# Two decoder layers with mixers and experts: the order of VectorE's, ScalarE's and GpSimd's work in the mixers, and of the last turned product in each expert

## The chip, the cores and the metric

The kernel runs on one core of a Trainium2 chip. Its engines are TensorE (PE, matrix products), VectorE (DVE), ScalarE (ACT), GpSimd (POOL) and SyncE (SP), which here only issues loads of weights. The metric is the device time of one execution in microseconds (us), the median of several. Each engine runs its own instructions in their written order and waits for semaphores of the others.

## The reference

Two layers for 256 prompt tokens and 8 sample tokens (264 columns in all). Every layer: RMSNorm, one input projection, three parallel branches, one output projection, residual; then RMSNorm and SwiGLU, dense in layer 0, and top 2 of 8 experts in layer 1.

```
u = h @ w_in;  xa, ga, xb, zb, xc, gc = split(u)
a     = xa * sigmoid(ga);  a = causal_dwconv(a, 31 taps)        # branch A, "wide taps"
a_out = silu(group_layernorm(a))                               # mean, subtract, square, mean, root, reciprocal
cb    = silu(causal_dwconv(xb, 4 taps));  q, k from cb, v from xb
hb    = mLSTM(q, k, v, gates)                                   # branch B: scores, numerators / denominators
b_out = sigmoid(zb) * (head_layernorm(hb) + skip * cb)
xcv   = causal_dwconv(xc, 4 taps);  hc = rglru(xcv)             # branch C: a scan over positions
c_out = hc * gelu(gc)
x     = x + concat(a_out, b_out, c_out) @ w_out
# experts: for e in 8: out += combine_e * ((silu(h @ gate_e) * (h @ up_e)) @ down_e)
```
The samples' matrix states are updated too (state = decay * state + key x value), and all new states are stored.

## The kernel before

Every weight matrix is streamed in units of up to 128 x 2048 numbers (six buffers, `raw`). To keep float32 precision each unit is split: ScalarE writes the high part (`whi`, three buffers; `hi(u)`, line 838, and `expert_hi`, line 1026), VectorE the low part (`low`, six buffers; `split_low`, line 317). The activations are split in the same way (`nhi`/`nlo`, `ehi`/`elo`, `fhi`/`flo`). A product is three matmuls: high x high, high x low, low x high (lines 464 to 466 for dense groups, 731 to 733 and 745 to 747 for experts). `used` counts the units that TensorE is done with; `expert_hi` of a unit waits until the unit three before it is used, and until its weights have landed.

An expert has 18 units, 0 to 17: gate and up products into the hidden layer (0 to 7 and 10 to 13), down products (8, 9, then 14, 15, then 16, 17). Hidden values are computed in three groups. For each, ScalarE takes silu of the gate part (`sgm`), VectorE multiplies (`product`, line 1640), TensorE turns the result (`turn_hidden`, line 753), ScalarE copies the turned rows as `fhi` (`f_high`, line 1080), and VectorE writes `flo` (`f_low`, line 1645). The last group (group 2, 384 wide) is turned between units 14 and 15, and TensorE needs its `fhi` and `flo` for units 16 and 17. Behind it TensorE turns the gathered token rows of the next expert; ScalarE and VectorE take them as `ehi` (line 1033) and `elo` (line 1535).

The mixers of a layer (`mixers(l)` on TensorE, `layer(l)` on the others) are one written order for each engine. VectorE does the 31 wide taps of branch A in two parts (`TAPS`, `conv_a_taps`, line 1295; one instruction for each tap and half of the channels), since it waits for others at two places. GpSimd writes the samples' value rows (`value_rows`, line 1776) over kT and qT, and branch A's product with the reciprocal (line 1773). TensorE computes the numerators (line 604 and following) in banks 4 to 7, then the third input group (`group(20 * l + 3)`, units 6 and 7 of the layer), turns the heads back (line 617), computes the prompt's state (line 625) and the samples' outer products (line 639), and starts the output product (units 8 and 9) when all sample states (`cs_new`, line 1462) are done.

Of the kernel before, what the change touches and what calls it, by code (L numbers as in the profile page):

```python
# [22 lines left out]
P = 128  # L23
# [7 lines left out]
H = 4  # L31
# [93 lines left out]
TAPS = (0, 20, 31)  # L125
# [3 lines left out]
def build(nc, a, out):  # L129
    ctx = ExitStack()  # L130
    with ctx:
# [278 lines left out]
        def _(pe):  # L410
# [231 lines left out]
            def mixers(l):  # L642
                mixer_gates(l)
                mixer_products(l)
                mixer_broadcast(l)
                mixer_keys_turned(l)
                sample_queries(l, (0, 1, 2))
                mixer_values_turned(l)
                mixer_scores(l)
                sample_queries(l, (3,))  # L650
                lna(l, 0)
                lna(l, 1)
                mixer_numerator(l)
                group(20 * l + 3, nhi, nlo)
                mixer_turn_back(l)
                mixer_prompt_state(l)
                mixer_samples(l)

                pe.wait_ge(S["y_hi"], 3 * l + 2)
                pe.wait_ge(S["y_lo"], 3 * l + 2)  # L660
                pe.wait_ge(S["cs_new"], 12 * (l + 1))
                group(20 * l + 4, nhi, nlo, (0,))
# [154 lines left out]
        def _(act):  # L817
# [50 lines left out]
            def layer(l):  # L868
# [87 lines left out]
                act.wait_ge(S["nq_ps"], 2 * l + 2)  # L956
                act.activation(nq[:, 3, :], ps[0:NB, 7, 0:P + 1], ACT.Copy).then_inc(S["nq_out"], 1)
                hi(U + 7)
                act.wait_ge(S["gg_in"], l + 1)
                act.activation(gg[:, :, :], gg[:, :, :], ACT.Gelu_apprx_tanh).then_inc(S["gg_done"], 1)  # L960
# [3 lines left out]
                act.activation(sga[:, :, :], ac[:, :, :], ACT.Square).then_inc(S["lna_sq"], 1)  # L964
                act.wait_ge(S["lna_ps"], 2 * (l + 1))
# [9 lines left out]
                hi(U + 8)  # L975
                for h in range(H):
                    last = act.activation(cb[:, h, :], cb[:, h, :], ACT.Copy, scale=B_(l, 6, h))
                last.then_inc(S["sk_done"], 1)
                act.wait_ge(S["lna_done"], l + 1)
# [6 lines left out]
                hi(U + 9)  # L986
                act.wait_ge(S["rg_done"], l + 1)
                act.activation(nhi[:, 6:8, :], gg[:, :, :], ACT.Copy).then_inc(S["y_hi"], 1)
                act.wait_ge(free[0], freed(20 * l + 3))
                act.activation(vT[:, :, :], vT[:, :, :], ACT.Sigmoid).then_inc(S["sz_done"], 1)  # L990
                act.wait_ge(S["cp_ps"], l + 1)
                act.activation(Cp[:, :, :], ps[:, 0:4, 0:P + 1], ACT.Copy).then_inc(S["cp_out"], 1)
                act.wait_ge(S["yb_done"], l + 1)
                act.activation(nhi[:, 2:6, :], cb[:, :, :], ACT.Copy).then_inc(S["y_hi"], 1)
                hi(U + 10)
# [68 lines left out]
            def expert(it):  # L1064
                first = isinstance(it, int) and it == 0

                def h_(c):
                    if not (first and c < 3):
                        expert_hi(it, c)

                def silu(g, c):
                    act.wait_ge(used, it * NU + ND + c + 1)
                    if not (first and g == 0):
                        act.wait_ge(S["hm_done"], it * 3 + g)
                    act.activation(sgm[:, 0:FGW[g]], bank(2 * (g % 2), FGW[g]), ACT.Silu).then_inc(S["sgm_done"], 1)
# [12 lines left out]
                h_(5)  # L1088
                if not first:
                    y_store(it)  # L1090
                for c in range(6, 9):
                    h_(c)
                f_high(0, 6)
                h_(9)
                silu(1, 5)
                for c in range(10, 15):
                    h_(c)
                f_high(1, 7)
                silu(2, 11)
                h_(15)  # L1100
                h_(16)
                f_high(2, 2)
                h_(17)
                if not first:
                    act.wait_ge(S["y_out"], it * 16)
                take_turned(it + 1)
# [25 lines left out]
        def _(dve):  # L1132
            steps = [0]

            def step(ins):
                steps[0] += 1
                ins.then_inc(S["dve_step"], 1)
# [114 lines left out]
            def layer(l):  # L1252
# [87 lines left out]
                step(dve.tensor_tensor(ix[:, :, :], ix[:, :, :], xcv[:, :, :], ALU.mult))  # L1340
                dve.wait_ge(S["rg_act"], 4 * (l + 1))
# [3 lines left out]
                conv_a_taps(1)  # L1345
                dve.wait_ge(S["E_done"], l + 1)
                dve.tensor_copy(gcol[:, :, :], E[:, :, :].rearrange("p h (c k) -> p h c k", k=P)[:, :, 1:3, P - 1]).then_inc(S["gcol_done"], 1)
                dve.wait_ge(S["gcol_done"], l + 1)
                for h in range(H):
                    dve.wait_ge(S["s_ps"], 4 * l + h + 1)  # L1350
                    last = dve.tensor_tensor(E[:, h, :], E[:, h, :], ps[:, h, 0:384], ALU.mult)
                last.then_inc(S["P_done"], 1)
                dve.wait_ge(S["lna_ps"], 2 * l + 1)
                dve.tensor_tensor(ac[:, :, :], ac[:, :, :], ps[:, 4:6, 0:T], ALU.subtract).then_inc(S["lna_xm"], 1)

# [7 lines left out]
                step(dve.tensor_tensor(gk[:, 2, :], gk[:, 2, :], gs[:, :], ALU.mult))  # L1363
                lo(U + 7)
# [8 lines left out]

                dve.wait_ge(S["rg_sqrt"], l + 1)
                step(dve.tensor_tensor(ix[:, :, :], ix[:, :, :], tmp, ALU.mult))
                settle()
                h0 = prm[:, PC0:PEND].rearrange("p (i l r) -> p i l r", i=2, l=2)[:, :, l, 8:16]
                step(dve.tensor_tensor(xcv[:, :, TP:T], ra[:, :, TP:T], h0, ALU.mult))
                for i in range(2):
                    step(dve.tensor_tensor_scan(xcv[:, i, 0:TP], ra[:, i, 0:TP], ix[:, i, 0:TP], 0.0, ALU.mult, ALU.add))  # L1380
                settle(2)
                step(dve.tensor_tensor(xcv[:, :, TP:T], xcv[:, :, TP:T], ix[:, :, TP:T], ALU.add))
                settle()
                dve.wait_ge(S["gg_done"], l + 1)
                dve.tensor_tensor(gg[:, :, :], gg[:, :, :], xcv[:, :, :], ALU.mult).then_inc(S["rg_done"], 1)
                dve.wait_ge(S["lna_rt"], l + 1)
                dve.reciprocal(sga[:, :, :], sga[:, :, :]).then_inc(S["lna_inv"], 1)
# [50 lines left out]
                lo(U + 8)  # L1438
# [29 lines left out]
                dve.tensor_tensor(nlo[:, 2:6, :], cb[:, :, :], nhi[:, 2:6, :].bitcast(F32), ALU.subtract).then_inc(S["y_lo"], 1)  # L1468
                lo(U + 9)
                sample_states(4, 12)  # L1470
# [157 lines left out]
            def expert(it):  # L1628
# [32 lines left out]
                l_(15)  # L1661
                l_(16)
                f_low(2, 2)
# [32 lines left out]
        def _(pool):  # L1696
# [39 lines left out]
            def layer(l):  # L1736
# [29 lines left out]
                pool.wait_ge(S["P_done"], l + 1)  # L1766
# [4 lines left out]

# [157 lines left out]
```

## Time and profile before

| what | value |
|---|---|
| median of 3 runs | 992.15 us (989.92 to 992.47) |
| profiled execution, its own time | 992.45 us |
| its span | 990.6 us |
| TensorE, busy | 894.7 us (90%) |
| VectorE, busy | 728.9 us (74%) |
| ScalarE, busy | 540.8 us (55%) |
| GpSimd, busy | 62.8 us (6%) |
| granted TensorE clock, mean | 0.931 |

The span is the time from the first to the last instruction; what lies around it is 1.85 us. Busy is the time in which an engine executed an instruction. The two mixers lie at about 60 to 146 us and 420 to 507 us, the experts at about 560 to 958 us.

### The profile page before, as it was taken

The numbers are of one execution on the slowest core, as the hardware profiler recorded it, in microseconds if no ns is written. First come the engines' busy times: TensorE is split into PE (matmuls) and PEld (weight loads), VectorE is DVE, ScalarE is ACT, GpSimd is POOL, SyncE is SP. The second block draws the span as 40 slices with busy tenths as digits, with TensorE's granted clock in tenths as the row PEclk, the third lists the DMA queues.
The fourth block names the chain that finished last, engine by engine and source line by source line (L and its number), as shares of the span: only waits on it lengthen the run. The fifth ranks groups of instructions, "written<-read, shape, count | busy, mean of one in ns | idle before, by whom it ended". The sixth has DMA issues, their size and how long they took to land.

```text
span 990.6 us, 14166 instructions
## 1 busy us (share of the span) xinstructions
PE 894.7 (90%) x5391; PEld 793.6 (80%) x5391; DVE 728.9 (74%) x965; ACT 540.8 (55%) x560; POOL 62.8 (6%) x104
## 2 busy tenths in 40 slices
PE   4998889899999999997898699999999999999960
PEld 4986759899999999975776688888888878887850
DVE  4877983466556446958865688888888888888856
ACT  5327442534434335157502578777777777777740
POOL 2000233000000000011030200000000000000011
PEclk9999769899999999998969599999999999999985
DMA  8820118975536546510234299999999999999933
GB/s 331 336 84 1 46 71 338 420 286 173 187 110 234 191 171 246 216 44 1 86 139 149 88 345 353 396 353 401 356 378 382 381 346 380 367 385 357 395 113 123
DMA packets 40145, 241.70 MB, mean 244 GB/s; under 512 B 5048, under 2 KB 5400, under 8 KB 19344
## 3 DMA queue, kind: packets, MB, share of 16 engines
q1 hardware_dynamic: 32576, 208.53, 55.7%
q0 software_dynamic: 5936, 27.19, 7.0%
q10 hardware_dynamic: 1584, 5.30, 1.3%
q8 instruction: 34, 0.56, 0.2%
q14 instruction: 15, 0.12, 0.0%
HBM read 215.54 MB, written 26.04 MB: 244 GB/s over the span
## 4 chain that ended last, share of the span: by engine, by line
PE 77%; DVE 13%; ACT 6%; issue 2%; DMA 2%; POOLq 0%; ACTq 0%; DVEq 0%; POOL 0%
PE ps L464 11%; PE ps L465 11%; PE ps L466 11%; PE ps L731 8%; PE ps L733 8%; PE ps L732 8%; PE ps L745 3%; PE ps L747 3%; PE ps L746 3%; DVE low L317 3%; DVE ac L1295 2%; PE ps L639 1%; PE ps L479 1%; ACT whi L1026 1%; PE ps L415 1%
## 5 line engine op out<-in xcount | busy, mean ns | idle before, releaser
L317 DVE TENSOR_TENSOR low<-raw,whi 128x2048 fp32r<-128x2048 f32 (+2 forms) x204 | 432.6, 2131 | 117.5 <-ACT whi L838 61.4
L1026 ACT ACTIVATE whi<-raw 128x2048 fp32r<-128x2048 f32 (+1 forms) x144 | 254.9, 1775 | 84.5 <-PE ps L733 35.1
L464 PE MATMUL ps<-nhi,whi 128*128 128x264 f32 x736 | 215.2, 292 | 18.7 <-DVE low L317 13.2
L465 PE MATMUL ps<-nlo,whi 128*128 128x264 f32 x736 | 213.4, 290 | 0.0
L466 PE MATMUL ps<-nhi,low 128*128 128x264 f32 x736 | 212.5, 289 | 0.0
L838 ACT ACTIVATE whi<-raw 128x2048 fp32r<-128x2048 f32 (+1 forms) x60 | 109.4, 1826 | 157.0 <-PE ps L466 155.9
L464 PEld LDWEIGHTS ps<-nhi,whi 128*128 128x128 f32 x736 | 143.2, 195 | 20.3 <-issue 20.2
L731 PE MATMUL ps<-whi,ehi 128*128 128x512 f32 (+1 forms) x384 | 145.6, 379 | 5.9 <-issue 3.5
L733 PE MATMUL ps<-whi,elo 128*128 128x512 f32 (+1 forms) x384 | 143.5, 374 | 0.0
L465 PEld LDWEIGHTS ps<-nlo,whi 128*128 128x128 f32 x736 | 143.1, 194 | 0.1
L732 PE MATMUL ps<-low,ehi 128*128 128x512 f32 (+1 forms) x384 | 143.0, 372 | 0.0
L466 PEld LDWEIGHTS ps<-nhi,low 128*128 128x128 f32 x736 | 142.6, 194 | 0.0
L731 PEld LDWEIGHTS ps<-whi,ehi 128*128 128x128 f32 x384 | 72.5, 189 | 19.6 <-issue 9.2
L733 PEld LDWEIGHTS ps<-whi,elo 128*128 128x128 f32 x384 | 72.4, 188 | 10.5
L732 PEld LDWEIGHTS ps<-low,ehi 128*128 128x128 f32 x384 | 72.6, 189 | 9.8
L745 PE MATMUL ps<-whi,fhi 128*128 128x512 f32 x176 | 69.8, 397 | 7.0 <-DVE flo L1645 7.0
L747 PE MATMUL ps<-whi,flo 128*128 128x512 f32 x176 | 68.7, 390 | 0.0
L746 PE MATMUL ps<-low,fhi 128*128 128x512 f32 x176 | 68.6, 390 | 0.0
L464 PE MATMUL ps<-hhi,whi 128*128 128x264 f32 x176 | 50.1, 285 | 0.0
L465 PE MATMUL ps<-hlo,whi 128*128 128x264 f32 x176 | 50.1, 284 | 0.0
L466 PE MATMUL ps<-hhi,low 128*128 128x264 f32 x176 | 50.0, 284 | 0.0
L1295 DVE SCALAR_TENSOR_TENSOR ac<-apad,prm,ac 128x256 f32<-128x256 f32 x120 | 47.8, 475 | 0.0
(355 smaller groups left out, 1102.8 us busy)
## 6 DMA issues: line engine op xcount, KB each, us to landing
raw<-in_w_experts SPq DMA_DIRECT2D x104, 1024.0 KB, 7.0
raw<-in_w_dense SPq DMA_DIRECT2D x54, 1024.0 KB, 4.8
raw<-in_w_experts SPq DMA_DIRECT2D x32, 768.0 KB, 6.5
xs<-zero POOLq DMA_DIRECT2D x5, 2560.0 KB, 29.3
Cs<-in_state_c POOLq DMA_DIRECT2D x2, 2064.0 KB, 11.3
out_new_s<-Cs POOLq DMA_DIRECT2D x2, 2064.0 KB, 7.4
xe<-xs SPq DMA_DIRECT2D x8, 512.0 KB, 8.6
raw<-in_w_experts SPq DMA_DIRECT2D x8, 512.0 KB, 6.4
```

Source lines behind the costliest of these rows:

```text
L317: return engine.tensor_tensor(low[:, u % NRAW, part], raw[:, u % NRAW, part], whi[:, u % NHI, part].bitcast(F32), ALU.subtract)
L464: pe.matmul(o, hi[:, k, c], xhi[:, kx, :], start=first, stop=False)
L465: pe.matmul(o, hi[:, k, c], xlo[:, kx, :], start=False, stop=False)
L466: last = pe.matmul(o, lo[:, k, c], xhi[:, kx, :], start=False, stop=end)
L731: pe.matmul(bank(b, w), ehi[:, k0 + k, :], hi[:, k, :], start=(k0 + k == 0), stop=False)
L732: pe.matmul(bank(b, w), ehi[:, k0 + k, :], lo[:, k, :], start=False, stop=False)
L733: last = pe.matmul(bank(b, w), elo[:, k0 + k, :], hi[:, k, :], start=False, stop=(k0 + k == KT - 1))
L745: pe.matmul(bank(4 + half), fh, hi[:, k, s], start=(t == 0), stop=False)
L746: pe.matmul(bank(4 + half), fh, lo[:, k, s], start=False, stop=False)
L747: last = pe.matmul(bank(4 + half), fl, hi[:, k, s], start=False, stop=(t == 10))
L838: act.activation(whi[:, u % NHI, 0:n], raw[:, u % NRAW, 0:n], ACT.Copy).then_inc(hi_done, 1)
L1026: act.activation(whi[:, c % NHI, 0:kt * w], raw[:, c % NRAW, 0:kt * w], ACT.Copy).then_inc(hi_done, 1)
```

## The change

In the experts: the copy of the last turned product (`f_high(2, 2)`) stands ahead of `h_(16)` on ScalarE, and `f_low(2, 2)` ahead of `l_(16)` on VectorE.

In both mixers:
- `TAPS`: taps 0 to 25 instead of 0 to 19 in the first part, so 12 more instructions there and 10 instead of 22 in the second; the second part stands ahead of the wait for `rg_act`.
- VectorE: the small products with `qk` stand ahead of the products of E with the scores; the scan of branch C behind branch A's subtraction of the mean, ahead of the low part of unit 7 and the products with `nq`; the reciprocal of branch A and the product of branch C with the gate behind the normalised heads; the low part of unit 8 behind the first sample states.
- ScalarE: both roots and the square ahead of the high part of unit 7 and the last copy of `nq`; gelu behind the root of the heads; the sigmoid of z and the copy of the prompt's state ahead of branch A's silu; the high parts of units 8 and 9 behind all three high parts of the branches.
- TensorE: the first mean of branch A ahead of the last head's sample queries.
- GpSimd: the value rows wait for `num_ps` (numerators done) instead of `P_done`.

```diff
-TAPS = (0, 20, 31)
+TAPS = (0, 26, 31)
# TensorE
                 mixer_scores(l)
+                lna(l, 0)
                 sample_queries(l, (3,))
-                lna(l, 0)
                 lna(l, 1)
# ScalarE, mixers
-                act.wait_ge(S["nq_ps"], 2 * l + 2)
-                act.activation(nq[:, 3, :], ps[0:NB, 7, 0:P + 1], ACT.Copy).then_inc(S["nq_out"], 1)
-                hi(U + 7)
-                act.wait_ge(S["gg_in"], l + 1)
-                act.activation(gg[:, :, :], gg[:, :, :], ACT.Gelu_apprx_tanh).then_inc(S["gg_done"], 1)
                 act.wait_ge(S["rg_dve"], l + 1)
                 act.activation(tmp, tmp, ACT.Sqrt).then_inc(S["rg_sqrt"], 1)
                 act.wait_ge(S["lna_xm"], l + 1)
                 act.activation(sga[:, :, :], ac[:, :, :], ACT.Square).then_inc(S["lna_sq"], 1)
+                hi(U + 7)
+                act.wait_ge(S["nq_ps"], 2 * l + 2)
+                act.activation(nq[:, 3, :], ps[0:NB, 7, 0:P + 1], ACT.Copy).then_inc(S["nq_out"], 1)
...
-                hi(U + 8)
+                act.wait_ge(S["gg_in"], l + 1)
+                act.activation(gg[:, :, :], gg[:, :, :], ACT.Gelu_apprx_tanh).then_inc(S["gg_done"], 1)
# ScalarE, experts
                 silu(2, 11)
                 h_(15)
+                f_high(2, 2)
                 h_(16)
-                f_high(2, 2)
                 h_(17)
# VectorE, mixers
                 step(dve.tensor_tensor(ix[:, :, :], ix[:, :, :], xcv[:, :, :], ALU.mult))
+                conv_a_taps(1)
                 dve.wait_ge(S["rg_act"], 4 * (l + 1))
                 step(dve.tensor_tensor(sq, ra[:, :, :], ra[:, :, :], ALU.mult))
                 settle()
                 dve.scalar_tensor_tensor(tmp, sq, 1.0, tmp, ALU.add, ALU.mult).then_inc(S["rg_dve"], 1)
-                conv_a_taps(1)
...
-                dve.wait_ge(S["gg_done"], l + 1)
-                dve.tensor_tensor(gg[:, :, :], gg[:, :, :], xcv[:, :, :], ALU.mult).then_inc(S["rg_done"], 1)
-                dve.wait_ge(S["lna_rt"], l + 1)
-                dve.reciprocal(sga[:, :, :], sga[:, :, :]).then_inc(S["lna_inv"], 1)
...
                 last.then_inc(S["h_norm"], 1)
-                lo(U + 8)
+                dve.wait_ge(S["lna_rt"], l + 1)
+                dve.reciprocal(sga[:, :, :], sga[:, :, :]).then_inc(S["lna_inv"], 1)
+                dve.wait_ge(S["gg_done"], l + 1)
+                dve.tensor_tensor(gg[:, :, :], gg[:, :, :], xcv[:, :, :], ALU.mult).then_inc(S["rg_done"], 1)
...
+                lo(U + 8)
+                sample_states(4, 8)
                 lo(U + 9)
-                sample_states(4, 12)
+                sample_states(8, 12)
# VectorE, experts
                 l_(15)
+                f_low(2, 2)
                 l_(16)
-                f_low(2, 2)
                 l_(17)
# GpSimd
-                pool.wait_ge(S["P_done"], l + 1)
+                pool.wait_ge(S["num_ps"], l + 1)
```

ScalarE's instructions in the tail of an expert, units 15 to 17, as a difference (`raw_in3` to `raw_in5` are the landed weights of units 15 to 17, `fT_ps` says that the product is turned):

```order
 L1025 REGISTER_ALU [waits raw_in3]
 L1026 ACTIVATE whi<-raw 128x2048 [waits unit_used]
+L1078 REGISTER_ALU
+L1080 ACTIVATE fhi<-ps 128x384 [waits fT_ps]
 L1025 REGISTER_ALU [waits raw_in4]
 L1026 ACTIVATE whi<-raw 128x2048 [waits unit_used]
-L1078 REGISTER_ALU
-L1080 ACTIVATE fhi<-ps 128x384 [waits fT_ps]
 L1025 REGISTER_ALU [waits raw_in5]
 L1026 ACTIVATE whi<-raw 128x1024 [waits unit_used]
```
The copy of the turned product moved ahead of the high part of unit 16.

VectorE's instructions in the same tail, before:

```order
L1640 TENSOR_TENSOR hm<-sgm,ps 128x384 [waits fT_ps,unit_used,sgm_done]
L1491 REGISTER_ALU
L317 TENSOR_TENSOR low<-raw,whi 128x2048 [waits hi_done]
L1491 REGISTER_ALU
L317 TENSOR_TENSOR low<-raw,whi 128x2048 [waits hi_done]
L1645 TENSOR_TENSOR flo<-ps,fhi 128x384 [waits fhi_done]
L1491 REGISTER_ALU
L317 TENSOR_TENSOR low<-raw,whi 128x1024 [waits hi_done]
```
and now, with line numbers one less:

```order
L1639 TENSOR_TENSOR hm<-sgm,ps 128x384 [waits fT_ps,unit_used,sgm_done]
L1490 REGISTER_ALU
L317 TENSOR_TENSOR low<-raw,whi 128x2048 [waits hi_done]
L1644 TENSOR_TENSOR flo<-ps,fhi 128x384 [waits fhi_done]
L1490 REGISTER_ALU
L317 TENSOR_TENSOR low<-raw,whi 128x2048 [waits hi_done]
L1490 REGISTER_ALU
L317 TENSOR_TENSOR low<-raw,whi 128x1024 [waits hi_done]
```
The low part of the turned product moved ahead of the low part of unit 16.

VectorE's instructions around the normalised heads of a mixer (E), before (`sga` is branch A's root, `gg` the gate of branch C, `vT` holds z):

```order
L1385 TENSOR_TENSOR gg<-gg,xcv 128x528 [waits gg_done,dve_step]
L1387 RECIPROCAL sga<-sga 128x528 [waits lna_rt]
L1409 SCALAR_TENSOR_TENSOR inv<-Cp,cols 8x4 [waits num_ps,dve_step,pads]
...
L1434 TENSOR_SCALAR E<-Cp,mv,hr 8x128 x4
L317 TENSOR_TENSOR low<-raw,whi 128x2048 [waits hi_done]
L1171 TENSOR_TENSOR vT<-ps,rstd 128x1056 [waits v_out,unit_used]
```
and now:

```order
L1380 SCALAR_TENSOR_TENSOR Cp<-v,gk,Cp 8x129 [waits dve_step] x3
L1402 SCALAR_TENSOR_TENSOR inv<-Cp,cols 8x4 [waits num_ps,dve_step,pads]
...
L1427 TENSOR_SCALAR E<-Cp,mv,hr 8x128 x4
L1432 RECIPROCAL sga<-sga 128x528 [waits lna_rt]
L1434 TENSOR_TENSOR gg<-gg,xcv 128x528 [waits gg_done]
L1171 TENSOR_TENSOR vT<-ps,rstd 128x1056 [waits v_out,unit_used]
```
The reciprocal and the product moved behind the heads, and the low part of unit 8 left this place.

## Rows read from the trace of the kernel before

**Rows 1.** The page's first part, busy time, share of the span, instructions

```profile
PE 894.7 (90%) x5391; PEld 793.6 (80%) x5391; DVE 728.9 (74%) x965; ACT 540.8 (55%) x560; POOL 62.8 (6%) x104
```

**Rows 2.** One stretch of experts: us, busy (x instructions), clock, DMA share

```profile
663.00:712.00 49.00, 47.86 (x230) 40.57 (x229) 43.10 (x33) 37.60 (x34) 0.00 (x0) 1.00 0.97 378
```

**Rows 3.** TensorE's waits, experts: who for whom, us, times, longest

```profile
PE ps L745 <- DVE flo L1645: 7.0, 8, 1.4
PE ps L731 <- DVE low L317: 2.4, 7, 0.3
```

**Rows 4.** Order of time, ScalarE, tail: start, us, instruction, count, idle before

```profile
700.87 1.92 ACT L1026 ACTIVATE whi<-raw 128x2048 fp32r<-128x2048 f32 x1 [0.68 <-DMA raw<-in_w_experts]
704.15 0.49 ACT L1080 ACTIVATE fhi<-ps 128x384 fp32r<-128x384 f32 x1 [1.36 <-PE ps L753]
704.54 1.05 ACT L1026 ACTIVATE whi<-raw 128x1024 fp32r<-128x1024 f32 x1
705.49 2.16 ACT L1033 ACTIVATE ehi<-ps,prm 128x128 fp32r<-128x128 f32 x8
707.78 1.92 ACT L1026 ACTIVATE whi<-raw 128x2048 fp32r<-128x2048 f32 x1
```

**Rows 5.** The same for VectorE

```profile
705.23 0.55 DVE L1645 TENSOR_TENSOR flo<-ps,fhi 128x384 fp32r<-128x384 f32 x1
705.70 1.21 DVE L317 TENSOR_TENSOR low<-raw,whi 128x1024 fp32r<-128x1024 f32 x1
706.83 2.15 DVE L1535 SCALAR_TENSOR_TENSOR elo<-ps,prm,ehi 128x128 fp32r<-128x128 f32 x8
709.73 2.29 DVE L317 TENSOR_TENSOR low<-raw,whi 128x2048 fp32r<-128x2048 f32 x1 [0.75 <-ACT whi L1026]
```

**Rows 6.** The same for TensorE

```profile
703.63 0.49 PE L753 MATMUL ps<-ident,hm 128*128 128x128 f32 x3
...
707.58 0.39 PE L745 MATMUL ps<-whi,fhi 128*128 128x512 f32 x1
...
712.17 0.47 PE L731 MATMUL ps<-whi,ehi 128*128 128x512 f32 x1 [0.35 <-DVE low L317]
```

**Rows 7.** Order of time, VectorE, the first mixer

```profile
68.10 0.71 DVE L1171 TENSOR_TENSOR gg<-ps,rstd 128x528 f32<-128x528 f32 x1 [5.58 <-PE ps L466]
...
88.75 0.71 DVE L1342 TENSOR_TENSOR wq<-ra 128x528 f32<-128x528 f32 x1 [3.97 <-ACT ra L935]
...
90.12 8.79 DVE L1295 SCALAR_TENSOR_TENSOR ac<-apad,prm,ac 128x256 f32<-128x256 f32 x22
...
101.50 1.64 DVE L1359 TENSOR_TENSOR qk<-qk,ident 8x32 f32<-8x32 f32 x1
...
111.76 3.44 DVE L1387 RECIPROCAL sga<-sga 128x528 f32<-128x528 f32 x1
...
126.17 1.24 DVE L1171 TENSOR_TENSOR vT<-ps,rstd 128x1056 f32<-128x1056 f32 x1
...
132.41 0.70 DVE L1451 TENSOR_TENSOR nlo<-ac,nhi 128x528 fp32r<-128x528 f32 x1
```

**Rows 8.** TensorE, the first mixer

```profile
94.81 1.94 PE L574 MATMUL ps<-Cs,Qm 128*8 128x129 f32 x16
...
106.18 2.09 PE L604 MATMUL ps<-v,E 128*128 128x129 f32 x8 [0.70 <-ACT sga L966]
...
110.58 0.39 PE L608 MATMUL ps<-v,E 128*128 128x129 f32 x2
...
146.43 0.56 PE L464 MATMUL ps<-nhi,whi 128*128 128x264 f32 x1 [0.85 <-issue]
```

**Rows 9.** GpSimd, the first mixer

```profile
101.19 1.90 POOL L1776 TENSOR_TENSOR kT<-v,gsm 8x1032 f32<-8x1032 f32 x1 [11.64 <-issue]
```

**Rows 10.** ScalarE, the first mixer

```profile
128.76 1.28 ACT L990 ACT_TABLE_LOAD   x1
130.05 1.08 ACT L990 ACTIVATE vT<-vT 128x1056 f32<-128x1056 f32 x1
```

More of the change, by code:

```diff
@@ L978, in layer @@
                 last.then_inc(S["sk_done"], 1)
+                act.wait_ge(free[0], freed(20 * l + 3))
+                act.activation(vT[:, :, :], vT[:, :, :], ACT.Sigmoid).then_inc(S["sz_done"], 1)
+                act.wait_ge(S["cp_ps"], l + 1)
+                act.activation(Cp[:, :, :], ps[:, 0:4, 0:P + 1], ACT.Copy).then_inc(S["cp_out"], 1)
                 act.wait_ge(S["lna_done"], l + 1)
@@ L985, in layer @@
                 act.activation(nhi[:, 0:2, :], ac[:, :, :], ACT.Copy).then_inc(S["y_hi"], 1)
-                hi(U + 9)
                 act.wait_ge(S["rg_done"], l + 1)
                 act.activation(nhi[:, 6:8, :], gg[:, :, :], ACT.Copy).then_inc(S["y_hi"], 1)
[L989 to L992, printed above, removed]
                 act.wait_ge(S["yb_done"], l + 1)
                 act.activation(nhi[:, 2:6, :], cb[:, :, :], ACT.Copy).then_inc(S["y_hi"], 1)
+                hi(U + 8)
+                hi(U + 9)
                 hi(U + 10)
@@ L1344, in layer @@
                 dve.scalar_tensor_tensor(tmp, sq, 1.0, tmp, ALU.add, ALU.mult).then_inc(S["rg_dve"], 1)
-                conv_a_taps(1)
                 dve.wait_ge(S["E_done"], l + 1)
                 dve.tensor_copy(gcol[:, :, :], E[:, :, :].rearrange("p h (c k) -> p h c k", k=P)[:, :, 1:3, P - 1]).then_inc(S["gcol_done"], 1)
[L1348 to L1354, printed above, removed]
                 dve.wait_ge(S["nq_out"], 2 * l + 1)
@@ L1363, in layer @@
                 step(dve.tensor_tensor(gk[:, 2, :], gk[:, 2, :], gs[:, :], ALU.mult))
+                dve.wait_ge(S["gcol_done"], l + 1)
+                for h in range(H):
+                    dve.wait_ge(S["s_ps"], 4 * l + h + 1)
+                    last = dve.tensor_tensor(E[:, h, :], E[:, h, :], ps[:, h, 0:384], ALU.mult)
+                last.then_inc(S["P_done"], 1)
+                dve.wait_ge(S["lna_ps"], 2 * l + 1)
+                dve.tensor_tensor(ac[:, :, :], ac[:, :, :], ps[:, 4:6, 0:T], ALU.subtract).then_inc(S["lna_xm"], 1)
+                dve.wait_ge(S["rg_sqrt"], l + 1)
+                step(dve.tensor_tensor(ix[:, :, :], ix[:, :, :], tmp, ALU.mult))
+                settle()
+                h0 = prm[:, PC0:PEND].rearrange("p (i l r) -> p i l r", i=2, l=2)[:, :, l, 8:16]
+                step(dve.tensor_tensor(xcv[:, :, TP:T], ra[:, :, TP:T], h0, ALU.mult))
+                for i in range(2):
+                    step(dve.tensor_tensor_scan(xcv[:, i, 0:TP], ra[:, i, 0:TP], ix[:, i, 0:TP], 0.0, ALU.mult, ALU.add))
+                settle(2)
+                step(dve.tensor_tensor(xcv[:, :, TP:T], xcv[:, :, TP:T], ix[:, :, TP:T], ALU.add))
                 lo(U + 7)
@@ L1372, in layer @@
                     step(dve.scalar_tensor_tensor(nq[:, h, :], v1[0:NB, 2, h, :], gk[:, 2, h:h + 1], nq[:, h, :], ALU.mult, ALU.add))
[L1374 to L1383, printed above, removed]
-                dve.wait_ge(S["gg_done"], l + 1)
-                dve.tensor_tensor(gg[:, :, :], gg[:, :, :], xcv[:, :, :], ALU.mult).then_inc(S["rg_done"], 1)
-                dve.wait_ge(S["lna_rt"], l + 1)
-                dve.reciprocal(sga[:, :, :], sga[:, :, :]).then_inc(S["lna_inv"], 1)
                 ht = E[:, :, :].rearrange("p h c -> p (h c)").rearrange("p (t c) -> p t c", t=3)
```

## The prediction

> **What bounds the kernel now.** I read four views. The page's first part says that TensorE is busy for 90% of the span [rows 1], so whatever delays it is lost, and another engine's time counts only where TensorE waits for it. The table of stretches [rows 2] takes one expert's round (49 us): TensorE busy 47.9 us at a granted clock of 1.00, the DMA engines at 0.97. Both are near full, so the waits must say who sets the pace. The list of waits over the eight experts [rows 3] names only VectorE's low parts: 7.0 us in eight waits for flo and 2.4 us in seven for low. No wait of TensorE for a transfer is in it. So a round is TensorE's own work plus 1.2 us, and each microsecond by which a low part comes late is a microsecond of the kernel, eight times over. The third view is the order of time in one expert's tail [rows 4 to 6], the fourth the first layer's mixer [rows 7 to 10]; there the engines hand over to one another and TensorE waits.
>
> **The change part by part: the experts.** Unit n is a slot of weights; ScalarE makes its high part, VectorE its low part, TensorE needs both. Before, ScalarE makes the high part of unit 16 and then copies the last turned product (fhi); VectorE makes low 16 and then flo. Now fhi stands ahead of high 16 and flo ahead of low 16. fhi can't start before TensorE has turned the product. In the expert shown the turns start at 703.63 and end at 704.12 [rows 6], and fhi starts at 704.15, after 1.36 us of idle time [rows 4]. High 16 ran in that gap, at 700.87. Behind the new order it can't.
>
> I count from T = 704.12, the end of the turns. fhi takes 0.49 us, overlapping its successor by 0.10, so high 16 starts at T+0.42 and, at 1.92 us [rows 4], ends at T+2.34. Low 16 takes 2.29 us (the full-size row in [rows 5]) and ends at T+4.7. TensorE starts about 0.15 us after a low part ends: in [rows 5, 6] one ends at 709.73+2.29 = 712.02, and the product starts at 712.17. So unit 16's product starts at T+4.84. Today it starts at 707.58 = T+3.46 [rows 6]: a new wait of **1.38 us**. Nothing is gained for it: flo now starts at 705.23 and ends at 705.78 [rows 5], 1.8 us before TensorE wants it.
>
> What is late next: high 17 (1.05) ends at T+3.3, the eight ehi copies (2.16) at T+5.4, the next expert's high 0 (1.92) at T+7.4 [rows 4]. On VectorE low 17 (1.21) follows low 16 and ends at T+5.8, elo (2.15) at T+7.9, the next low 0 (2.29) at T+10.1 [rows 5]. TensorE, after its own stall, is done with units 16 and 17 at T+4.84+4.2 = T+9.0 (18 matmuls; in [rows 6] from 707.58 to 0.35 us before 712.17) and waits until T+10.2. Before, it began the next expert at 712.17 = T+8.05 [rows 6]. So a boundary between experts costs **2.2 us**, of which 1.38 is in the tail. The second unit of the next expert isn't late: high 1 needs unit 16 done (T+7.6), low 1 ends at T+12.3, and TensorE wants it at T+13.0. Seven boundaries and one last tail: 7 x 2.17 + 1.38 = 16.6 us.
>
> Against this stands what TensorE gives up elsewhere. Part of the 7.0 us [rows 3] comes from high parts that wait for a late transfer, as the 0.68 us in [rows 4]. With longer rounds the transfers have more time. Bounds are 0 and the whole 7.0; the longest single wait is 1.4 and the mean 0.9, so most is the ordinary handover, and I take 1.5. Experts: **+15.1 us**.
>
> **The mixers.** Twelve more wide taps at 8.79/22 = 0.40 us [rows 7] are 4.8 us in a pause of 5.58 us [rows 7]: nothing. (Were the pause shorter, each would cost 0.4.) The ten that are left (4.0 us) go into the pause of 3.97 before the product for the recurrence [rows 7]: nothing again. With that the 8.79 us of taps leave the path to the mean of branch A, but not all comes back, since the scores end only at 94.8 and the mean now follows them where queries of 1.94 us stood [rows 8]. From mean to numerators I keep the old durations, with the queries inside: numerators start at about 101.1 rather than 106.18 and end near 105.7 rather than 110.7 [rows 8].
>
> VectorE's first division then starts at 105.7. Today it starts behind the reciprocal of branch A, at 111.76+3.44 = 115.2 [rows 7]; that reciprocal and a product are moved behind the normalised heads. It is 9.5 us ahead. It is given back in three steps.
> (a) To the scaling of z (vT, 126.17 [rows 7]) come the reciprocal and the product, 4.1 us together, minus the low part of 2.2 us that left; and GpSimd's value rows. They now start with the numerators' end, the moment VectorE divides. Today they run from 101.19, 1.90 us each [rows 9], and a product of VectorE's of 8x32 took 1.64 us beside them [rows 7]. The bounds are 0 and two such blocks, 3.8 us; I take one, 1.9. Sum 3.8.
> (b) From there to branch A's low part (nlo<-ac, 132.41, so 6.2 us now [rows 7]): silu of branch A moves behind the copy of the prompt's state. The chain is scaling 1.2 [rows 7], TensorE's state products 3.5, copy 0.6, table load 1.28 [rows 10], silu 1.1 and high part 0.6 (each as in the same view of the first mixer, small rows that aren't shown), and a value row of 1.9 [rows 9] half in the way: 9.4 us. Lost 3.2. This is a new wait of VectorE's, about 4 us long.
> (c) From there to the output product (146.43 [rows 8]) the low part of unit 8 is added (2.2), some waits of 0.6 close: lost 1.6.
> Sum 3.8 + 3.2 + 1.6 = 8.6 against 9.5: the output product starts 0.9 us earlier. The second layer has the same chain; no row here separates it, and I take 1.0. Mixers: **-1.9 us**, from -6 (no block) to +2 (two blocks).
>
> On the block the Trainium skill (SBUF — State Buffer, "Who interferes with whom") says that a VectorE instruction with two inputs in SBUF and a GpSimd instruction that reads SBUF shut each other out for a whole instruction. The 8x32 product has two such inputs, and its 1.64 us end as the first value row does: the trace agrees. By that rule only the first two small divisions can be caught, so the bounds stay as they are.
> The Trainium skill (ScalarE: Activation LUTs, "What ACT_TABLE_LOAD costs") gives a switch of tables 1.38 us of draining on top of the 1.28 of the load. In [rows 10] the next activation starts 0.01 us after the load's end, so the trace doesn't show it. By the rule step (b) would cost 1.4 us more in each layer.
>
> **The sum.** +15.1 - 1.9 = +13.2 us on the profiled execution's own 992.45 us: 1005.7. The median of the three runs is 0.3 us lower, so 1005.4.
>
> **The rivals.**
> A: each expert pays only the 1.38 us; the next one's start is not late, because ScalarE makes its high 0 during TensorE's stall. For it: ScalarE sits idle for 1.36 us in the tail [rows 4] and has room. Against: VectorE has no gap from low 16 to low 0 in my count. 8 x 1.38 = 11.0, less 1.5 and 1.9: 7.6 us, so 999.8.
> B, the other side: the transfers set the round. If the 0.97 of [rows 2] is what ends it, TensorE's new wait lies inside time that it would have lost to late units, and the tail costs nothing. The 7.0 us of flo waits would have to shrink as much as the new waits grow; that covers 7.0 of 16.6 at the most as [rows 3] stands, and only a TensorE that runs ahead of its data would give the rest. In that case the mixers' gain is left, with value rows that don't collide (-5.7 us): 986.5. It decides from where TensorE's idle time per round is over 2.2 us; the rows give 1.2.
> C: the mixers lose: both value rows block the divisions (+1.9 a layer) and the tables cost more than the row says (+1.4 a layer). +6.6 us on the forecast: 1012.0.
> D: the new order does nothing in the experts, because high 16 already waits past the turns for its slot or its weights. In [rows 4] it starts 3.3 us before fhi, so this needs another behaviour in the other seven. Then 990.3.
>
> **How the numbers follow.** Forecast 0.76, A 0.11, B 0.03, C 0.06, D 0.04. The forecast's own range is 1001 to 1009. Opened towards A, and with the whole 7.0 us given back, it becomes 999.5 to 1010. What this kernel's runs can tell from no change is about 0.3%, 3 us. Slower by more: forecast, A and C, 0.93. Faster by more: B and part of D, 0.04. The rest, 0.03, is D within 3 us.
>
> **What would show it.** In each expert a wait of TensorE of about 1.4 us for low at unit 16's product, and 1.1 to 1.2 us for low at the next expert's start instead of 0.35. Rounds of 51 us instead of 48.9. Fewer waits of ScalarE for transfers. In the mixers: numerators near 101, VectorE idle about 4 us before branch A's low part, one value row beside the first divisions, the output product at 145 to 146. The prediction is wrong if rounds stay under 50 us, if high 16 starts before fhi all the same, or if the mixers move by more than 3 us each.

## The result and the profile after

| | before | after |
|---|---|---|
| median of 5 runs | 991.21 us (989.63 to 992.47) | 1001.75 us (1000.99 to 1003.33) |
| profiled execution: own time, span | 992.45, 990.6 us | 1001.1, 999.3 us |
| mean granted clock | 0.931 | 0.940 |

The ratio is 1.0103, with a 95% interval of 1.0083 to 1.0124: the change costs about 10 us. The page's first part, to be read beside [rows 1]:

```profile
PE 890.3 (89%) x5391; PEld 787.3 (79%) x5391; DVE 730.9 (73%) x965; ACT 539.0 (54%) x560; POOL 65.5 (7%) x104
```

TensorE is busy for 4.4 us less in a span that is 8.7 us longer. So 13 us of new idle time stand somewhere, and other products got cheaper. The list of TensorE's waits over the eight experts, after (for whom, us in total, times, longest), beside [rows 3]:

```profile
PE ps L745 <- DVE low L317: 9.4, 8, 1.2
PE ps L731 <- DVE low L317: 7.4, 7, 1.1
PE ps L745 <- DVE flo L1644: 5.1, 9, 0.6
```

The first row is new: eight waits of 1.18 us. The second was 2.4 us for seven and is 7.4. The third was 7.0 and is 5.1. Together 21.9 us against 9.4.

To find the rest I cut both spans at the same instructions of TensorE: each layer's first scores and first output product, the first product of the first expert, and the end of the last product.

| stretch | before | after | difference | predicted |
|---|---|---|---|---|
| start to the scores, layer 0 | 92.00 | 92.55 | +0.55 | 0 |
| scores to output product, layer 0 | 54.43 | 52.06 | -2.37 | -0.9 |
| output product to layer 1's scores | 305.72 | 303.66 | -2.06 | 0 |
| scores to output product, layer 1 | 55.07 | 51.55 | -3.52 | -1.0 |
| output product to the first expert | 57.03 | 56.03 | -1.00 | 0 |
| the eight experts | 393.73 | 409.81 | +16.08 | +15.1 |
| behind them | 32.62 | 33.64 | +1.02 | 0 |
| sum | 990.6 | 999.3 | +8.7 | +13.2 |

Layer 1's scores start at 452.15 us before and at 448.27 after. The other ends of these stretches that the rows ahead of the prediction don't have, TensorE in order of time (start, us, instruction, count, idle before), before:

```profile
92.00 0.70 PE L583 MATMUL ps<-qT,kT 128*128 128x256 f32 x2
...
507.22 0.56 PE L464 MATMUL ps<-nhi,whi 128*128 128x264 f32 x1 [0.85 <-issue]
...
564.25 0.77 PE L731 MATMUL ps<-whi,ehi 128*128 128x512 f32 x1 [3.47 <-issue]
...
957.59 0.39 PE L747 MATMUL ps<-whi,flo 128*128 128x512 f32 x1
```

And after:

```profile
92.55 0.70 PE L583 MATMUL ps<-qT,kT 128*128 128x256 f32 x2
...
144.61 0.56 PE L464 MATMUL ps<-nhi,whi 128*128 128x264 f32 x1 [2.22 <-issue]
...
499.82 0.56 PE L464 MATMUL ps<-nhi,whi 128*128 128x264 f32 x1 [2.22 <-issue]
...
555.85 0.76 PE L731 MATMUL ps<-whi,ehi 128*128 128x512 f32 x1 [3.48 <-issue]
...
965.27 0.39 PE L747 MATMUL ps<-whi,flo 128*128 128x512 f32 x1
```

The experts cost about what was forecast. All that lies ahead of them gave 8.4 us where 1.9 were forecast. Not all of this is the change's: the stretch from the output product to layer 1's scores takes 303.1 to 303.3 us in three of the test kernels below that have the old mixers, and 305.78 in one that has new ones, so its 2.06 us are a difference between single executions. What the change did is in the two stretches from scores to output product, 5.9 us together. In the three test kernels with the old mixers these two take 109.8 to 110.8 us (109.5 in the trace of before), in the changed kernel 103.6 and in its mixers' part alone 103.1, so 5.9 to 7.7 us less. The tail of one expert after the change, ScalarE, beside [rows 4]:

```profile
701.04 0.49 ACT L1080 ACTIVATE fhi<-ps 128x384 fp32r<-128x384 f32 x1 [3.96 <-PE ps L753]
```

VectorE in it, beside [rows 5]:

```profile
701.57 0.56 DVE L1644 TENSOR_TENSOR flo<-ps,fhi 128x384 fp32r<-128x384 f32 x1 [1.56 <-ACT fhi L1080]
703.37 3.43 DVE L317 TENSOR_TENSOR low<-raw,whi 128x2048 fp32r<-128x2048 f32 x2 [1.25 <-ACT whi L1026]
```

TensorE in it, beside [rows 6]:

```profile
700.52 0.49 PE L753 MATMUL ps<-ident,hm 128*128 128x128 f32 x3
...
705.81 0.47 PE L745 MATMUL ps<-whi,fhi 128*128 128x512 f32 x1 [1.18 <-DVE low L317]
...
711.22 0.47 PE L731 MATMUL ps<-whi,ehi 128*128 128x512 f32 x1 [1.06 <-DVE low L317]
```

The turns end at 701.01. Unit 16's product starts 4.80 us later (4.84 forecast), the next expert 10.21 us later (10.2 forecast). The first distance is the same, to 0.01 us, in all eight tails of this kernel, the second at all seven boundaries; before they were 3.46 to 3.48 and 8.05 to 8.07. ScalarE stood idle for 3.96 us in front of fhi, VectorE for 1.56 and then 1.25 us, and TensorE paid for it twice.

### The profile page after: what moved, and what is told of

It reads as the page before. It is cut to its first block, busy times and chain, and to the rows that moved or that the text cites. A ratio compares the mean times of both kernels' runs of the same rounds, so it can differ in the third digit from the quotient of the medians.

```text
span 999.3 us, 14164 instructions
## 1 busy us (share of the span) xinstructions
PE 890.3 (89%) x5391; PEld 787.3 (79%) x5391; DVE 730.9 (73%) x965; ACT 539.0 (54%) x560; POOL 65.5 (7%) x104
## 4 chain that ended last, share of the span: by engine, by line
PE 38%; DVE 9%; issue 3%; ACT 2%; DMA 1%; DVEq 0%; POOLq 0%; ACTq 0%; POOL 0%
PE ps L731 8%; PE ps L733 8%; PE ps L732 8%; DVE low L317 3%; PE ps L745 3%; PE ps L747 2%; PE ps L746 2%; ACT whi L1026 2%; DVE elo L1534 1%; PE ps L753 1%; PE ps L464 1%; PE ps L465 1%; PE ps L466 1%; DVE xtok L1680 1%; PE ps L801 1%
## 5 line engine op out<-in xcount | busy, mean ns | idle before, releaser
L731 PEld LDWEIGHTS ps<-whi,ehi 128*128 128x128 f32 x384 | 72.8, 189 | 24.2 <-ACT whi L1026 10.2
L745 PE MATMUL ps<-whi,fhi 128*128 128x512 f32 x176 | 70.7, 402 | 14.6 <-DVE low L317 9.4
L745 PEld LDWEIGHTS ps<-whi,fhi 128*128 128x128 f32 x176 | 33.0, 188 | 27.0 <-issue 13.3
```

Source lines behind the costliest of these rows:

```text
L731: pe.matmul(bank(b, w), ehi[:, k0 + k, :], hi[:, k, :], start=(k0 + k == 0), stop=False)
L745: pe.matmul(bank(4 + half), fh, hi[:, k, s], start=(t == 0), stop=False)
```

## Experiments

Each kernel's time stands beside that of the kernel before in the same session: 992.12 us for the first four tests, 991.46 for the last four.

### The mixers' part alone

The changed kernel with these two orders put back:

```diff
                 h_(15)
-                f_high(2, 2)
                 h_(16)
+                f_high(2, 2)
...
                 l_(15)
-                f_low(2, 2)
                 l_(16)
+                f_low(2, 2)
```

> The change without its expert part. Theory (two independent parts: the mixers give about 4 us in all, the experts' tail takes about 12): the time falls below the kernel before by 3 to 5 us, 986 to 988 against 991, and a round of an expert is 49 us again, with 0.35 us of wait for low at its start and none at unit 16. Rival (the mixers' earlier end moves the transfers and costs the experts something): no gain over before, with rounds above 49.5 us.

Measured 984.96 us against 992.12: ratio 0.9932 (0.9917 to 0.9948), so -6.7 us. The waits in the experts are back at 7.2 us for flo and 2.4 for low. The size of the mixers' gain was forecast too small, here as in the prediction.

### The experts' part alone

The kernel before, with the orders of the experts changed (the same four lines the other way round).

> The kernel before with only the expert part of the change. Theory: +12 to +13 us (1003 to 1004), the mixers' places in time unchanged, a wait of 1.2 us for low at unit 16 eight times and of 1.1 us at a round's start seven times. Rival (part of the loss seen with the whole change comes from the mixers or from run to run): less than 9 us.

Measured 1007.13 us: ratio 1.0144 (1.0123 to 1.0166), +14.3 us. The waits:

```profile
PE ps L745 <- DVE low L317: 9.4, 8, 1.2
PE ps L745 <- DVE flo L1645: 8.1, 10, 1.4
PE ps L731 <- DVE low L317: 7.4, 7, 1.1
```

The two rows for low are those of the whole change to the tenth. The interval runs from 12.2 to 16.5 us: the prediction's +15.1 lies well inside it, and the expected 12 to 13, taken from the list of waits alone, at its lower end. The waits for flo are 8.1 us here, more than before's 7.0. The parts add up to +7.6 us where the whole costs +10.2; the intervals (about 2 us each way) don't rule out that they simply add.

### VectorE's half and ScalarE's half of the experts' part

The first kernel is before with only this changed:

```diff
                 l_(15)
+                f_low(2, 2)
                 l_(16)
-                f_low(2, 2)
```

> The kernel before, with only VectorE's flo moved ahead of low 16; ScalarE keeps high 16 ahead of fhi. Theory (the loss comes from ScalarE: high 16 stands behind a copy that waits for the turns): here high 16 is early, low 16 ends about 3.4 us behind the turns' end, TensorE waits 0.0 to 0.2 us at unit 16 and about 1 us longer than before at a round's start; +4 to +7 us. Rival (VectorE's wait for fhi is the cost in itself): as much as both moves together, +12 us or more.

Measured 998.11 us against 991.46: ratio 1.0070 (1.0049 to 1.0091), +6.7 us. The waits of TensorE:

```profile
PE ps L731 <- DVE low L317: 7.5, 7, 1.1
PE ps L745 <- DVE flo L1645: 6.4, 9, 1.4
```

No wait for low 16 is left, since high 16 was ready: unit 16's product starts 3.46 to 3.48 us behind the turns, as before. The wait for the next expert's first low part is at 1.1 us, and that expert starts 0.8 us later than before, 8.87 us behind the turns instead of 8.05. VectorE in one tail shows why: it stood still in front of flo with high 16 long made.

```profile
704.62 0.56 DVE L1645 TENSOR_TENSOR flo<-ps,fhi 128x384 fp32r<-128x384 f32 x1 [1.58 <-ACT fhi L1080]
705.09 3.42 DVE L317 TENSOR_TENSOR low<-raw,whi 128x2048 fp32r<-128x2048 f32 x2
```

The second is before with only this changed:

```diff
                 h_(15)
+                f_high(2, 2)
                 h_(16)
-                f_high(2, 2)
```

> The kernel before, with only ScalarE's fhi moved ahead of high 16; VectorE keeps low 16 ahead of flo. Theory (high 16 late, and flo now behind the late low 16): TensorE waits for flo, 1.6 to 1.8 us at unit 16, and 1.5 us at a round's start; 2.6 us a round, +15 to +20 us, more than the two moves together. Rival (VectorE's order decides): under +6 us.

Measured 1014.81 us: ratio 1.0232 (1.0211 to 1.0254) and +23.4 us by the medians, above the expected range. The waits for flo are now 22.4 us, 14.6 of them at unit 16, eight waits of 1.6 to 1.9 us, near the expected 1.6 to 1.8. The next expert starts 2.6 us later than before at five of the seven boundaries, as expected, and 3.2 us later at two; where the rest of the excess comes from wasn't traced. VectorE in one tail is:

```profile
710.38 2.29 DVE L317 TENSOR_TENSOR low<-raw,whi 128x2048 fp32r<-128x2048 f32 x1 [3.37 <-ACT whi L1026]
712.59 0.55 DVE L1645 TENSOR_TENSOR flo<-ps,fhi 128x384 fp32r<-128x384 f32 x1
```

So the two orders cost at different places. The late unit 16 comes from ScalarE's order alone: high 16 is late, and VectorE's low 16 with it (3.37 us idle). The late start of the next expert comes with either. VectorE's new order costs 6.7 us by itself, but beside ScalarE's it takes 9 us off, because flo then goes into that idle time.

### The value rows held back further

The mixers' part alone, with GpSimd's first value rows behind the normalised heads:

```diff
-                pool.wait_ge(S["num_ps"], l + 1)
+                pool.wait_ge(S["h_norm"], l + 1)
```

> The mixers' part alone, with GpSimd's value rows waiting for the normalised heads (h_norm) instead of the numerators. Theory (the first value rows hold back VectorE's two small divisions, 1.70 and 1.85 us, on the path): those two take 0.1 and 0.16 us, everything behind them comes about 3.4 us earlier in each layer, 5 to 7 us less than the mixers alone. Rival (the path goes over TensorE's third input group, whose end at about 115 us is near the heads' 116): less than 2 us in a layer, the rest lost in a wait of VectorE for TensorE.

VectorE's first divisions in the mixers' part alone, and below them GpSimd's first value row in the same kernel (the second follows at 103.10):

```profile
101.45 1.70 DVE L1402 SCALAR_TENSOR_TENSOR inv<-Cp,cols 8x4 f32<-8x4 f32 x1
103.18 1.84 DVE L1404 TENSOR_TENSOR inv<-inv,Cp 8x4 f32<-8x4 f32 x1
```

```profile
101.08 2.05 POOL L1774 TENSOR_TENSOR kT<-v,gsm 8x1032 f32<-8x1032 f32 x1 [12.81 <-issue]
```

With the rows held back, VectorE:

```profile
102.87 0.15 DVE L1402 SCALAR_TENSOR_TENSOR inv<-Cp,cols 8x4 f32<-8x4 f32 x1
...
111.75 3.43 DVE L1432 RECIPROCAL sga<-sga 128x528 f32<-128x528 f32 x1
115.12 2.54 DVE L1434 TENSOR_TENSOR gg<-gg,xcv 128x528 f32<-128x528 f32 x1
```

Both value rows collide with a division, 1.70 + 1.84 us instead of 0.15 + 0.15: 3.2 us a layer. Held back, GpSimd's list collides with the gate product instead (2.54 us here, 0.63 in the kernel above): the second value row runs until 115.83 and branch A's product right behind it until 117.08, and the gate product, begun at 115.12, ends 0.6 us after that. From VectorE's low part of unit 7 to the output product the first layer takes 43.19 us against 44.51, 1.3 us less; from scores to output product the second layer takes 0.9 less. Measured 982.2 us (ratio 0.9902) against 984.96 for the mixers' part, a little more than these two and less than the expected 5 to 7; the intervals of the two overlap (0.9879 to 0.9925 here), so the times alone don't settle it, the rows do.

The Trainium skill (SBUF — State Buffer, "Who interferes with whom") says that a VectorE instruction with two inputs in SBUF and a GpSimd instruction that reads SBUF exclude each other for a whole instruction, and that one with at most one input there isn't touched outside VectorE's two-port modes. The traces agree on both: two-input divisions of 8x4 numbers took 1.70 and 1.84 us, the reciprocal, with one input, kept its 3.43 us beside two value rows, and in the kernel before a reduction of 8x32 numbers with one input took 0.17 us beside the second value row, between two products of 1.64 and 1.60 us.

### The taps alone

Before, with `TAPS` changed and the second part ahead of `rg_act`, and none of the other orders:

```diff
-TAPS = (0, 20, 31)
+TAPS = (0, 26, 31)
...
+                conv_a_taps(1)
                 dve.wait_ge(S["rg_act"], 4 * (l + 1))
...
-                conv_a_taps(1)
```

> The kernel before with only the taps moved: 26 in the first part, the other 10 instructions ahead of the wait for rg_act. Theory (the 8.8 us of taps stood on the path to the scores' products and the mean, but ScalarE's order between them keeps some): VectorE's products with the scores start near 93 instead of 99, and the output products come 3 to 6 us earlier per layer, so 6 to 12 us off the time. Rival (the taps are hidden by ScalarE's high part of unit 7 and the gelu and root behind it, which end at 102.7 anyway): under 3 us in all.

Measured 984.99 us: ratio 0.9937 (0.9912 to 0.9962), -6.2 us, the same as the whole mixers' part as far as the intervals tell. TensorE in the first mixer:

```profile
90.24 0.70 PE L583 MATMUL ps<-qT,kT 128*128 128x256 f32 x2 [0.83 <-ACT E L946]
...
101.59 2.13 PE L594 MATMUL ps<-sga,gmean 128*128 128x264 f32 x4 [5.51 <-ACT sga L964]
...
104.42 2.09 PE L604 MATMUL ps<-v,E 128*128 128x129 f32 x8 [0.70 <-ACT sga L966]
...
141.35 0.56 PE L464 MATMUL ps<-nhi,whi 128*128 128x264 f32 x1 [0.85 <-issue]
```

From scores to numerators it takes 14.18 us, exactly as before; the whole mixers' part takes 7.69. Yet scores to output product takes 51.11 here and 51.54 there. In layer 1 it is 51.10 and 51.55. So the early numerators of the whole mixers' part were worth nothing in the end. My reading is that VectorE's list of work sets this stretch, and that the gain is the 8.8 us of taps that left it, less the waits that it has now; no run tests this by itself, and none separates the other orders of the mixers' part from one another.

### Silu ahead of the state's copy, then the gate product further back

The first is the kernel with the value rows held back, and ScalarE's silu and high part of branch A ahead of the copy of the prompt's state:

```diff
                 act.activation(vT[:, :, :], vT[:, :, :], ACT.Sigmoid).then_inc(S["sz_done"], 1)
-                act.wait_ge(S["cp_ps"], l + 1)
-                act.activation(Cp[:, :, :], ps[:, 0:4, 0:P + 1], ACT.Copy).then_inc(S["cp_out"], 1)
...
                 act.activation(nhi[:, 0:2, :], ac[:, :, :], ACT.Copy).then_inc(S["y_hi"], 1)
+                act.wait_ge(S["cp_ps"], l + 1)
+                act.activation(Cp[:, :, :], ps[:, 0:4, 0:P + 1], ACT.Copy).then_inc(S["cp_out"], 1)
```

> The mixers alone with late value rows, and in addition branch A's silu and its high part ahead of the copy of the prompt's state on ScalarE. Theory (VectorE idles 4.7 us before nlo<-ac because silu stands behind a copy that waits for TensorE's state products): that pause shrinks to 1.5 us or less, and the output product starts 2 to 3 us earlier per layer: 976 to 979. Rival (the samples' chain of outer products, value rows and state updates sets the end anyway, and it starts with the copy): no gain, or a loss of 0.5 us per layer, since the copy comes later.

Measured 977.33 us: ratio 0.9853 (0.9824 to 0.9883), in the expected range. VectorE's wait before branch A's low part:

```profile
123.45 0.71 DVE L1448 TENSOR_TENSOR nlo<-ac,nhi 128x528 fp32r<-128x528 f32 x1 [1.35 <-ACT nhi L986]
```

It was 4.74 us in the two kernels that it builds on. Of the 3.4 us saved 1.9 come back in four short waits behind it, three of them for TensorE's outer products, which now end later than VectorE wants them. From scores to output product the layers are 1.1 and 1.5 us shorter, not 2 to 3. The second moves VectorE's gate product away from GpSimd's work as well:

```diff
-                dve.wait_ge(S["gg_done"], l + 1)
-                dve.tensor_tensor(gg[:, :, :], gg[:, :, :], xcv[:, :, :], ALU.mult).then_inc(S["rg_done"], 1)
...
                 for h in range(H):
                     step(dve.scalar_tensor_tensor(cb[:, h, :], bank(4 + h, T), B_(l, 5, h), cb[:, h, :], ALU.mult, ALU.add))
+                dve.wait_ge(S["gg_done"], l + 1)
+                dve.tensor_tensor(gg[:, :, :], gg[:, :, :], xcv[:, :, :], ALU.mult).then_inc(S["rg_done"], 1)
```

> As the last one, and branch C's gate product on VectorE behind the four skip products. Theory (this product met GpSimd's branch A product and took 2.54 instead of 0.63 us ahead of the scaling of z): the scaling starts 2.5 us earlier, the output product 1.5 to 2.5 us earlier per layer: 972 to 976. Rival (the end is set by silu, which waits for GpSimd's product at 117.1): under 1 us per layer.

Measured 971.52 us against 991.46: ratio 0.9816 (0.9789 to 0.9843). It beats both kernels, before by 18 us by the ratio (15.6 to 20.9), and lies just under the expected range. VectorE in the first mixer; TensorE's output product starts at 136.67:

```profile
115.44 1.18 DVE L1171 TENSOR_TENSOR vT<-ps,rstd 128x1056 f32<-128x1056 f32 x1
...
118.15 0.69 DVE L1443 TENSOR_TENSOR gg<-gg,xcv 128x528 f32<-128x528 f32 x1
...
120.87 0.71 DVE L1448 TENSOR_TENSOR nlo<-ac,nhi 128x528 fp32r<-128x528 f32 x1 [0.86 <-ACT nhi L986]
```

Neither a division nor the gate product meets a product of GpSimd's now. Scores to output product is 44.71 us in layer 0 and 45.07 in layer 1, 9.7 and 10.0 less than before, and 4.4 and 4.1 less than in the kernel above, where 1.5 to 2.5 were expected. The three waits for outer products are gone as well; why they closed wasn't traced.

## Why the prediction came out as it did

**Experts, the mechanism right, the term given back unsupported.** Every step of the cost was seen: fhi behind the turns, high 16 and low 16 behind it, the wait at unit 16, the late next start. The halves show which order costs what. Unit 16's product starts 1.34 us later than before (4.80 instead of 3.46 behind the turns, 1.38 forecast), and the next expert 2.16 us later (10.21 instead of 8.05, 2.17 forecast), each time. Seven boundaries and a last tail make 16.5 us where 16.6 were forecast.

The 1.5 us given back are another matter. In this trace the waits for flo fell from 7.0 to 5.1 us and ScalarE's waits for weights from 15.6 to 11.9. In the experts' part alone, with the same orders in the experts, they rose to 8.1 and 21.3. So no run shows that longer rounds give the transfers more time, as I had argued; the 1.9 us differ from one execution to another, and that they came near my 1.5 is luck.

In the profile the experts cost +16.1 against +15.1; the list of waits holds 12.5 of them. In the six rounds between first and last the sum closes: 6 x 2.16, less 1.6 us that their waits for flo fell, is 11.4, and the rounds went from 294.65 to 306.09 us, 49.1 to 51.0 each. The list shows less, since it counts a wait from the end of the product before. In the profile two products in a row overlap by 0.16 us (0.39 us long, 0.23 apart); across a wait they don't, so a start that is 1.34 us late stands in the list as 1.18. The rest shows as busy time: the same 1374 recorded products take 288.62 us instead of 286.96. The first expert has about 1 us more that isn't the order's: the mixers' part alone has one of 51.4 us too (50.3 before) without any new wait. It is the 1.00 us by which the first expert began earlier: from layer 1's output product to the first expert's end it takes 107.37 us before and 107.35 in the mixers' part alone. The six rounds (bounds, us, busy of each engine with its instructions, clock, DMA share, GB/s), before:

```profile
614.59:909.24 294.65, 286.96 (x1374) 243.33 (x1375) 257.50 (x192) 223.91 (x199) 0.00 (x0) 1.00 0.97 375
```

After:

```profile
609.37:915.46 306.09, 288.62 (x1374) 243.03 (x1375) 257.29 (x193) 222.49 (x199) 0.00 (x0) 1.00 0.95 360
```

**Mixers, the sign right and the size wrong: -1.9 forecast, -5.9 in the two stretches from scores to output product, -6.7 as a part alone.** The range was -6 to +2, so both are at its edge (the interval of the part alone, -5.2 to -8.2, reaches over it), and layer 1's 3.5 us are more than the 3 that the prediction named as a sign of being wrong. The total came out within its range all the same, since the experts' cost carries it. By the steps of the prediction, in the first layer:
- The taps cost nothing in their pauses: VectorE's first pause went from 5.58 to 0.82 us, the ten others left no idle time before the product for the recurrence. Right.
- The lead of the first division was the term that failed: 9.5 us forecast, and 11.9 measured from the scores (before they start at 92.00 and the division at 115.13; after, at 92.55 and 103.80). I kept TensorE's old durations for the two means and the numerators. They were those of a lower clock.

VectorE's first division before:

```profile
115.13 0.09 DVE L1409 SCALAR_TENSOR_TENSOR inv<-Cp,cols 8x4 f32<-8x4 f32 x1
```

And after, with the second:

```profile
103.80 1.70 DVE L1402 SCALAR_TENSOR_TENSOR inv<-Cp,cols 8x4 f32<-8x4 f32 x1
105.53 1.85 DVE L1404 TENSOR_TENSOR inv<-inv,Cp 8x4 f32<-8x4 f32 x1
```

The table of stretches around TensorE's means and numerators, before:

```profile
98.00:104.00 6.00, 2.01 (x6) 1.23 (x7) 5.90 (x12) 5.24 (x6) 2.81 (x2) 0.65 0.00 0
104.00:111.00 7.00, 6.30 (x30) 5.45 (x29) 6.97 (x15) 2.95 (x9) 0.97 (x1) 0.57 0.01 4
```

After:

```profile
98.00:104.00 6.00, 5.04 (x38) 4.43 (x37) 5.47 (x13) 4.54 (x11) 0.58 (x1) 1.00 0.01 4
104.00:111.00 7.00, 7.00 (x60) 7.00 (x59) 6.90 (x30) 0.00 (x0) 3.36 (x2) 1.00 0.14 23
```

TensorE's means, before, which lie ahead of the numerators in [rows 8]:

```profile
98.96 1.36 PE L594 MATMUL ps<-ac,gmean 128*128 128x264 f32 x4 [2.21 <-DVE ac L1295]
...
103.35 2.13 PE L594 MATMUL ps<-sga,gmean 128*128 128x264 f32 x4 [3.03 <-ACT sga L964]
```

After, with the numerators:

```profile
98.13 1.16 PE L594 MATMUL ps<-sga,gmean 128*128 128x264 f32 x4
100.25 1.16 PE L604 MATMUL ps<-v,E 128*128 128x129 f32 x8 [0.96 <-ACT sga L964]
...
102.81 0.39 PE L608 MATMUL ps<-v,E 128*128 128x129 f32 x2
```

The granted clock was 0.65 and then 0.57 of 2.4 GHz in the mean, near the lower level of 1.2 GHz, around two waits of 2.21 and 3.03 us among short products; it is 1.00, 2.4 GHz, where the waits are gone. The second mean's four products took 2.13 us before and 1.16 after, the first eight of the numerators 2.09 and 1.16, and from the first to the last of the numerators 4.40 and 2.56. With the first mean, 1.36 and 1.06, this is 3.1 us. The lead grew by 2.4 only: the numerators end at 103.20, and VectorE's own list ends its updates ahead of the division at 103.69.
- (a), to z's scaling: 3.8 forecast, 5.0 measured. Both value rows hit a division, not one. The divisions took 1.70 and 1.85 us, 3.3 us more than before where I had 1.9, which covers the difference.
- (b), to branch A's low part: 3.2 forecast, 2.4 measured, with the new wait of 4.47 us (about 4 forecast):

```profile
128.45 1.48 DVE L1448 TENSOR_TENSOR nlo<-ac,nhi 128x528 fp32r<-128x528 f32 x1 [4.47 <-ACT nhi L988]
```

  The Trainium skill (ScalarE: Activation LUTs, "What ACT_TABLE_LOAD costs") would put 1.4 us of draining on the switch of tables in it. Here too it doesn't show: the load starts 0.02 us behind the end of the copy of the state, at 125.32, and the next activation 0.02 us behind the load:

```profile
125.34 1.28 ACT L984 ACT_TABLE_LOAD   x1
126.64 1.11 ACT L984 ACTIVATE ac<-ac,prm 128x264 f32<-128x264 f32 x2
```

- (c), to the output product: 1.6 forecast, 2.1 measured. Branch A's low part itself is 0.8 of it: 1.48 us instead of 0.70, beside GpSimd's next value row (127.46 to 129.36), where the mixers' part alone had 0.71.

Given back 9.5 us of 11.9, so 2.4 us gained, where 8.6 of 9.5 left 0.9. The second layer gained 3.5 by the same stretch, the mixers' part alone 2.9 and 3.5. I had looked at one layer and taken 1.0 for the other without reading its rows.

The lead and what is given back aren't independent, as the taps alone show: there the second mean and the numerators have their old durations and the lead is only 4.3 us, but just 1.0 of it is given back, and the output product starts 51.11 us behind the scores, 0.9 sooner than in the changed kernel.

The other 2 us of the table, between the layers' stretches, aren't the change's. The stretch took 305.72 us in the trace of before, at a mean granted clock of 0.97, and 303.66 after, at 0.98. But three test kernels with the old mixers took 303.09 to 303.28, and the one with silu moved took 305.78 at 0.97. The start, too, differs between executions: the scores begin at 90.21 to 92.49 us in the three with the old mixers and at 90.21 to 92.01 in the five others.

**The rivals.** A fell: the next start waits 1.04 to 1.08 us, each time, and ScalarE did stand idle in the tail. B fell: the new waits stand in the time nearly whole, and its give-back isn't there in the experts' part alone. C's first half held, both value rows block; its second, the tables, is in no row. D fell: fhi came first in every tail. The lesson of C is that a block's price and a lead's size are separate terms: I had the first in the range, and kept the second fixed.

## What to carry to other kernels

In an engine's own list, an instruction that waits for another engine's latest result goes behind those that are ready: pulling it forward makes the ready ones wait with it, and the engines behind them too (here 3.96 us on ScalarE, 1.56 and 1.25 on VectorE, 2.16 a round on TensorE). When a change removes TensorE's waits among short products, look up the granted clock of that stretch before keeping its durations. And before a dozen moves in one stretch are made, find the engine whose list is the longest in it: here the taps' move alone gave all that the whole mixers' part gave, and the gain beyond it came from removing two collisions and one wait.

## What the runs showed of the hardware

- A VectorE instruction of 8x4 numbers, 0.15 us alone, with both inputs in SBUF, took 1.70 to 1.85 us beside a GpSimd product. A 128x528 product went from 0.63 to 2.54 us.
- Short products between waits of 2 to 3 us had a granted clock of 0.57 to 0.65, the same ones without the waits 1.00. With the taps alone, one wait of 5.51 us was left and the second mean and the numerators again took 2.13 and 2.09 us.
- A list of waits understates an added wait on TensorE: a start 1.34 us late stood in it as 1.18 us, since in the profile, whose ends of products are modelled, products in a row overlap by 0.16 us and across a wait they don't. Over six rounds this and the slower first product behind each wait (0.47 us instead of 0.39) stood as 1.7 us of longer busy time of the same products.
